# Unnormalised queries with their scale carried by the Exp, and a causal mask added by VectorE: one change to a two-block kernel

## The chip, the cores and the metric

The program runs on the 8 cores of one Trainium2 chip. Each core has TensorE (PE), VectorE (DVE), ScalarE (ACT), GpSimd (POOL) and SyncE (SP, which here only starts transfers). All cores compute the whole first block; in the second block each core computes the outputs of its own 128 tokens. The metric is the device time in microseconds of the slowest core.

## The reference, cut to what matters

The first block is a hybrid layer. From the normalised input it projects a Fourier branch, a gate and attention heads; the second block has a retention and a latent attention side by side, an output projection, a gated feed-forward layer and a gated embedding. Four pieces bear on the change:

```python
def attention_branch(q, k, v, q_g, k_g, cos, sin, n_tok):      # first block, 8 query heads, 2 key heads, HEAD_DIM 64
    q = apply_rope(rmsnorm(q, q_g), cos, sin)
    k = apply_rope(rmsnorm(k, k_g), cos, sin)
    ...                                                        # gqa_block per 128 queries

def gqa_block(q_blk, k, v):
    s = jnp.einsum('bkgqd,bksd->bkgqs', q_blk, k).astype(jnp.float32) * (HEAD_DIM ** -0.5)
    p = jax.nn.softmax(s, axis=-1)
    return jnp.einsum('bkgqs,bksd->bkgqd', p.astype(v.dtype), v)

def mla_causal(q, k, v):                                       # second block, 8 heads of 96
    ...
        s = jnp.einsum('bhqd,bhkd->bhqk', qi, kt).astype(jnp.float32) * scale
        s = jnp.where(mask[None, None], s, -1e30)
        pr = jax.nn.softmax(s, axis=-1).astype(vt.dtype)
```

`rmsnorm(q)` divides a query of 64 numbers by the root of its mean square plus EPS. RoPE is linear, so the divisor is one factor per query and head on a whole row of scores.

## The kernel before, in words

It is written by hand, without a scheduler: each engine has its own program, in which the order of the instructions is fixed, and counts of semaphores (`vec`, `acted`, `psum`, `pooled`) say what an instruction waits for. fp32 products are made of a high and a low fp32r part. PSUM has four pairs of banks, PS[A] to PS[D], in the profile psa to psd.

**Heads of the first block** (`pe_heads`, `act_heads`, `dve_heads`; 86 to 168 us). PE projects the key tile (j = 0), the values, four query tiles (j = 1 to 4, two heads each) and then the gates with `project` (L466). For each tile ACT copies the product to `raw1` and squares it (`act_head_in`, L746 to L754); PE sums the squares per head and token into 16 columns (`pe_head_sums`, L507); DVE makes the mean (L809), ACT the root (L761), DVE the reciprocal (L514). ACT then repeats each of these 16 numbers 64 times (`repeat`, L522), PE transposes the result in eight blocks (`pe_head_spread`, L532), and DVE, having applied gain and RoPE (`dve_turn`, L792 to L800), multiplies by it (`dve_head_out`, L828). `pe_gate(m)` waits for `dve_gate(m - 2)` (L902). Between gates 1 and 2 DVE runs `dve_fold` (L928 to L945), the folding of the Fourier input.

**Attention of the first block** (`pe_attention` and its fellows; about 270 to 470 us). It has 64 units of 128 queries by 1024 keys, in 16 groups of four. Per unit PE makes the scores (L1200, L1201) in psa or psb; DVE takes their maximum (L1362) and makes of it the negative bias of the Exp (L1365), which is joined with the maximum over the 16 meta keys; ACT runs the Exp with an accumulated sum (L1274); PE transposes the result, three units later (L1213); ACT and DVE copy it as high and low part (L1288, L1385). Per group PE makes 17 pairs of value products in thirds (L1244), the first of which waits for ACT's copies of the last output (L1336, L1340). The meta keys' scores are copied by ACT (L1304) and finished by DVE (L1353, L1356); POOL subtracts the bias (`pool_meta_x`, L1442), ACT runs their Exp (L1279), and POOL splits the result (L1465, L1468). POOL also stages the next queries (L1157, L1166) and multiplies outputs (L1455 to L1489).

**Latent attention of the second block** (`pe_mla` and its fellows; about 720 to 782 us). Per head h PE makes the scores of 128 queries by 1024 keys in psa, in two halves (L2205), and adds the mask to each half with a bf16 product of the identity (`EYEB`) and the mask (`MSKB`) (L2207). DVE takes the maximum (L2399) and the bias (L2401), ACT the Exp from psa to `PX` (L2377), PE transposes it (L2218), ACT and DVE copy it (L2385, L2393), PE multiplies by the values (L2226). The scores of head h + 1 wait for the Exp of head h. `FILL` lists what PE does behind the transposes of each head: retention scores `s` (L2243), outputs `o` (L2253), keys `k` (L2141), value products `v`. In between ACT and DVE split weights into parts (L1693, L1699).

## Time and profile before

| | us |
|---|---|
| median of 3 runs | 923.89 (923.31 to 923.91) |
| the profiled execution | 924.24 |
| span of its slowest core (core 6), granted TensorE clock 0.992 | 922.4 |
| spans of the others | 918.9 to 921.3, clock 0.991 to 0.996 |
| PE busy | 900.2 (98%) |
| DVE busy | 648.3 (70%) |
| ACT busy | 484.3 (53%) |
| POOL busy | 229.0 (25%) |

A busy share is an average over stages; what matters is who is waited for in each. The views that answer this are the chain of work that ended last (followed back from the last instruction to what released it), the busy times by stretch, and the timeline of one engine, where a bracket behind an instruction tells how long the engine had idled and what ended that. In the chain "issue" is time in which nothing shown is waited for. "PEld" is the weight load, which overlaps the matmuls.

### The profile page before, as it was taken

What the parts mean: (1) busy time and instruction counts of PE and PEld (TensorE: products, weight loads), DVE (VectorE), ACT (ScalarE), POOL (GpSimd) and SP (SyncE); (2) the same over time, 40 slices, a digit from 0 to 9 for tenths busy, and PEclk for the clock granted to TensorE, in tenths of its full rate; (3) what the DMA queues carried; (4) which work ended last, traced back from release to release, by engine and by line L of the source; (5) the groups of instructions that cost most, each with busy time, mean ns of one, the idle gap of its engine ahead of it and who ended that gap; (6) DMA issues with size and microseconds to landing.
All of it is one profiled execution on the core that took longest, in us unless ns stands there. A gap on an engine that the chain in (4) does not pass through costs nothing.

```text
span 922.4 us, 12418 instructions; the slowest of 8 cores (918.9 to 922.4 us)
## 1 busy us (share of the span) xinstructions
PE 900.2 (98%) x4756; PEld 758.8 (82%) x4762; DVE 648.3 (70%) x907; ACT 484.3 (53%) x797; POOL 229.0 (25%) x183
## 2 busy tenths in 40 slices
PE   7999999999999999999999999999999999999997
PEld 6999888788877888888768887899888788787876
DVE  5614475744389999999876587847557645899996
ACT  6301224021338999989863343346227535787784
POOL 0304523334213566566430013004022200000000
PEclk8999999999999999999999999999999999999999
DMA  8401111011300000000035621132018519799992
GB/s 249 163 24 27 43 47 46 23 46 47 115 1 1 1 1 1 1 2 1 1 94 180 205 72 49 28 92 69 24 41 240 160 36 307 222 340 323 338 324 77
DMA packets 28714, 93.65 MB, mean 102 GB/s; under 512 B 3248, under 2 KB 6064, under 8 KB 28656
## 3 DMA queue, kind: packets, MB, share of 16 engines
q1 hardware_dynamic: 27008, 89.28, 30.9%
q10 hardware_dynamic: 1648, 3.59, 1.4%
q8 instruction: 38, 0.62, 0.3%
q14 instruction: 20, 0.16, 0.1%
HBM read 92.33 MB, written 0.52 MB: 101 GB/s over the span
## 4 chain that ended last, share of the span: by engine, by line
PE 85%; DVE 8%; ACT 3%; DMA 2%; issue 1%; SPq 0%; ACTq 0%; DVEq 0%
PE psb L466 13%; PE psa L466 12%; PE psa L1718 8%; PE psd L1244 7%; PE psb L1718 7%; PE psc L1213 6%; PE psa L1891 2%; PE psb L1891 2%; DVE ul L1699 2%; PE psd L1718 2%; PE psa L2205 2%; PE psa L1201 2%; PE psa L1200 2%; PE psb L1200 1%; PE psb L1201 1%; DMA row_b_ple<-rows 1%
## 5 line engine op out<-in xcount | busy, mean ns | idle before, releaser
L1699 DVE TENSOR_TENSOR ul<-uraw,uh 128x1024 fp32r<-128x1024 f32 (+1 forms) x97 | 114.3, 1222 | 22.2 <-ACT uh L1693 22.0
L1693 ACT ACTIVATE uh<-uraw 128x1024 fp32r<-128x1024 f32 (+1 forms) x109 | 107.2, 1035 | 5.5 <-DMA uraw<-blocks 5.4
L1385 DVE TENSOR_TENSOR ptl<-psc,pth 128x512 fp32r<-128x512 f32 x128 | 82.2, 684 | 7.5 <-ACT pth L1288 7.3
L1699 POOL TENSOR_TENSOR ul<-uraw,uh 128x1024 fp32r<-128x1024 f32 (+1 forms) x12 | 31.1, 2599 | 195.7 <-ACT uh L1693 195.6
L1288 ACT ACTIVATE pth<-psc 128x512 fp32r<-128x512 f32 x128 | 69.7, 595 | 17.9 <-PE psc L1213 17.8
L485 POOL TENSOR_TENSOR wh<-wraw,one 128x1024 fp32r<-128x1024 f32 x16 | 31.9, 1992 | 164.0 <-PE psa L466 47.7
L1213 PE MATMUL psc<-sqc,pb 128*128 128x128 f32 x512 | 68.1, 275 | 2.3 <-DVE ptl L1385 1.1
L1213 PEld LDWEIGHTS psc<-sqc,pb 128*128 128x128 f32 x512 | 57.4, 140 | 9.3 <-ACT pth L1288 2.7
L1244 PE MATMUL psd<-pth,vs 128*128 128x512 f32 x128 | 51.6, 403 | 1.2 <-ACT ot L1340 1.2
L1244 PE MATMUL psd<-ptl,vs 128*128 128x512 f32 x128 | 50.4, 394 | 0.0
L488 POOL TENSOR_TENSOR wl<-wraw,wh 128x1024 fp32r<-128x1024 f32 x16 | 40.2, 2511 | 1.3
L1362 DVE TENSOR_REDUCE tiny<-psb 128x1 f32<-128x1024 f32 x32 | 38.9, 1216 | 0.0
L1362 DVE TENSOR_REDUCE tiny<-psa 128x1 f32<-128x1024 f32 x32 | 38.9, 1215 | 0.0
L494 ACT ACTIVATE wh<-wraw 128x1024 fp32r<-128x1024 f32 x16 | 16.9, 1057 | 38.7 <-PE psa L466 17.3
L1274 ACT ACTIVATE pb<-psa,tiny 128x1024 f32<-128x1024 f32 x32 | 35.8, 1119 | 0.1
L1274 ACT ACTIVATE pb<-psb,tiny 128x1024 f32<-128x1024 f32 x32 | 35.8, 1119 | 0.1
L466 PE MATMUL psa<-xh,wh 128*128 128x512 f32 (+1 forms) x112 | 35.2, 396 | 0.0
L466 PE MATMUL psb<-xh,wh 128*128 128x512 f32 (+1 forms) x112 | 34.5, 389 | 0.0
L466 PE MATMUL psa<-xl,wh 128*128 128x512 f32 (+1 forms) x112 | 34.4, 388 | 0.0
L466 PE MATMUL psa<-xh,wl 128*128 128x512 f32 (+1 forms) x112 | 34.2, 386 | 0.0
L466 PE MATMUL psb<-xl,wh 128*128 128x512 f32 (+1 forms) x112 | 33.9, 383 | 0.0
L466 PE MATMUL psb<-xh,wl 128*128 128x512 f32 (+1 forms) x112 | 33.7, 382 | 0.0
(682 smaller groups left out, 2500.7 us busy)
## 6 DMA issues: line engine op xcount, KB each, us to landing
uraw<-blocks SPq DMA_DIRECT2D x102, 512.0 KB, 15.7
wraw<-slabs SPq DMA_DIRECT2D x34, 512.0 KB, 3.8
x<-xT SPq DMA_DIRECT2D x8, 520.0 KB, 12.5
h<-xT SPq DMA_DIRECT2D x8, 512.0 KB, 10.8
uraw<-blocks SPq DMA_DIRECT2D x7, 384.0 KB, 3.0
rmask<-rmask ACTq DMA_DIRECT2D x4, 512.0 KB, 5.4
uraw<-blocks SPq DMA_DIRECT2D x4, 288.0 KB, 2.7
ct<-dft SPq DMA_DIRECT2D x1, 780.0 KB, 5.2
```

What stands on the lines that cost most here:

```text
L466: t = e.matmul(o, lhsT=weights[:, blk * P:blk * P + m], rhs=xx(kt, c0, cn), start=n == 0, stop=n == total - 1, skip_group_check=True)
L488: e.tensor_tensor(WL[j][:, :], RAW[:, j, :], WH[j][:, :], SUB).then_inc(*pooled.up(("split", s)))
L1213: t = e.transpose(PS[C][:, h, kt * P:kt * P + P], PB[u % 4][:, c:c + P], SQC[:, 0, :])
L1244: t = e.matmul(PS[Dp][:, 1, :], lhsT=VS1[s][:, kt, :], rhs=rh, start=n == 0, stop=n == 16, skip_group_check=True)
L1274: e.activation(PB[v][:, :], both(u % 2), ACT.Exp, scale=scale1, bias=NB1[:, w:w + 1], accum_out=RSA1[:, w:w + 1]).then_inc(*acted.up(("exp ...
L1288: e.activation(PTH[g % 2][:, 4 * h:4 * h + 4, v * P:v * P + P], PS[C][:, h, :].rearrange("p (k q) -> p k q", q=P), ACT.Copy).then_inc(*act ...
L1362: e.tensor_reduce(MXM[:, v:v + 1], both(u % 2), AX.X, MAX).then_inc(*vec.up(("max", u)))
L1385: e.tensor_tensor(PTL[g % 2][:, 4 * h:4 * h + 4, v * P:v * P + P], PS[C][:, h, :].rearrange("p (k q) -> p k q", q=P), PTH[g % 2][:, 4 * h: ...
L1693: e.activation(uh(u)[:, 0:w], URAW[raw_place(u)][:, 0:w], ACT.Copy).then_inc(*acted.up(("unit high", u)))
L1699: e.tensor_tensor(ul(u)[:, 0:w], URAW[raw_place(u)][:, 0:w], uh(u)[:, 0:w], SUB).then_inc(*done.up(("unit low", u)))
L1718: t = e.matmul(o, lhsT=tok, rhs=wt[:, x * w + c0:x * w + c0 + cn], start=n == 0, stop=n == total - 1, skip_group_check=True)
L1891: t = e.matmul(PS[(A, B)[h % 2]][:, b, :], lhsT=w, rhs=x[:, kt, b * HALF:b * HALF + HALF], start=n == 0, stop=n == 23, skip_group_check=True)
```

## The change

It has two parts that have nothing to do with each other.

1. **The queries of the first block are not normalised.** Repeat, spread and product (L522, L532, L828) stay for the keys alone. The reciprocal root of each query and head is kept in `RQ`, its negative in `RQN`, both 128 x 4 x 16; ACT's root has the scale 64 in it, so that 1/8 is included. The Exp of the attention takes `RQ` as its scale, one value per partition, in place of an immediate; the bias is (maximum x `RQN`), with the larger of the two maxima. The meta scores are kept unscaled, and POOL multiplies them by `RQ` before it adds the bias: two instructions in place of one. Waits for "heads" become waits for "head mean" or "minus rstd".
2. **The mask of the latent attention is added by DVE.** The bf16 products on PE go. One `tensor_tensor_reduce` on DVE reads the scores from PSUM and the mask from SBUF, writes their sum to `PX` and gives its maximum. The Exp then works in place on `PX`. The scores of head h + 1 wait for the maximum of head h instead of its Exp; the wait for PE's transposes of head h - 2, which frees `PX`, moves from ACT to DVE. The cast of the identity to bf16 goes.

```diff
         def act_head_norm(e, j):
             e.wait_ge(*vec.on(("head mean", j)))
             if j >= 1:
-                e.wait_ge(*psum.on(("head spread", j - 1)))
...
+                e.activation(mean_squares(j), mean_squares(j), ACT.Sqrt, scale=float(HD)
+                             ).then_inc(*acted.up(("head root", j)))
+                return
...
         def pe_head_sums(e, j):
             if j >= 2:
-                e.wait_ge(*vec.on(("heads", j - 2)))
+                e.wait_ge(*vec.on(("heads", 0) if j == 2 else ("head mean", j - 2)))
...
         def dve_head_rstd(e, j):
...
+            e.reciprocal(RQ[:, j - 1, :], RQ[:, j - 1, :]).then_inc(*vec.up(("head rstd", j)))
+            e.wait_ge(*vec.on(("head rstd", j)))
+            e.tensor_scalar(RQN[:, j - 1, :], RQ[:, j - 1, :], -1.0, None, MUL).then_inc(*vec.up(("minus rstd", j)))
...
         def pe_heads(e):
-                if j >= 2:
-                    pe_head_spread(e, j - 2)
+                if j == 2:
+                    pe_key_spread(e)
                 pe_head_sums(e, j - 1)
             pe_gate(e, 0)
-            pe_head_spread(e, 3)
             pe_head_sums(e, 4)
             pe_gate(e, 1)
-            pe_head_spread(e, 4)
...
+        def query_rows(x, g):
+            tile, s, c0 = g // 4, (g // 2) % 2, 8 * (g % 2)
+            return x[:, tile, c0 + s:c0 + 8:2]
+
+        def query_scale(x, u):
+            tile, s, qt = u // 16, (u // 8) % 2, u % 8
+            return x[:, tile, 2 * qt + s:2 * qt + s + 1]
...
-            e.activation(PB[v][:, :], both(u % 2), ACT.Exp, scale=scale1, bias=NB1[:, w:w + 1],
+            e.activation(PB[v][:, :], both(u % 2), ACT.Exp, scale=query_scale(RQ, u), bias=NB1[:, w:w + 1],
...
-            e.tensor_scalar(NB1[:, w:w + 1], MXM[:, v:v + 1], -scale1, MXT[:, w:w + 1], MUL, ALU.min
+            e.tensor_scalar(NB1[:, w:w + 1], MXM[:, v:v + 1], MXT[:, w:w + 1], query_scale(RQN, u), MAX, MUL
...
-            e.tensor_tensor(PM[g % 2][:, :, :], meta_scores(g), NB1[:, w].unsqueeze(2).to_broadcast([P, 4, META]), SUB
+            e.tensor_tensor(PM[g % 2][:, :, :], meta_scores(g), query_rows(RQ, g).unsqueeze(2).to_broadcast([P, 4, META]),
+                            MUL).then_inc(*pooled.up(("meta scaled", g)))
+            e.wait_ge(*pooled.on(("meta scaled", g)))
+            e.tensor_tensor(PM[g % 2][:, :, :], PM[g % 2][:, :, :], NB1[:, w].unsqueeze(2).to_broadcast([P, 4, META]), ADD
...
         def pe_mla_scores(e, h):
-                e.wait_ge(*vec.on("mask"))
             else:
-                e.wait_ge(*acted.on(("mla exp", h - 1)))
+                e.wait_ge(*vec.on(("mla max", h - 1)))
             for b in range(2):
-                o = PS[A][:, b, :]
-                e.matmul(o, lhsT=QM[0:MQK, h, :], rhs=KM[h % 4][0:MQK, b * HALF:b * HALF + HALF], start=True, stop=False,
-                         skip_group_check=True)
-                t = e.matmul(o, lhsT=EYEB[:, :], rhs=MSKB[:, b * HALF:b * HALF + HALF], start=False, stop=True,
-                             skip_group_check=True)
+                t = e.matmul(PS[A][:, b, :], lhsT=QM[0:MQK, h, :], rhs=KM[h % 4][0:MQK, b * HALF:b * HALF + HALF],
+                             start=True, stop=True, skip_group_check=True)
...
         def act_exp(e, h):
             e.wait_ge(*vec.on(("mla bias", h)))
...
-            e.activation(PX[h % 2][:, :], both(A), ACT.Exp, scale=mla_scale, bias=MBIAS[:, h:h + 1],
+            e.activation(PX[h % 2][:, :], PX[h % 2][:, :], ACT.Exp, scale=mla_scale, bias=MBIAS[:, h:h + 1],
...
         def dve_mla_bias(e, h):
             e.wait_ge(*psum.on(("mla s", h)))
-            e.tensor_reduce(MMAX[:, h:h + 1], both(A), AX.X, MAX).then_inc(*vec.up(("mla max", h)))
+            if h >= 2:
+                e.wait_ge(*psum.on(("mla turned", h - 2)))
...
+            e.tensor_tensor_reduce(out=PX[h % 2][:, :], in0=both(A), in1=MSKB[:, :], scale=1.0, scalar=-3e38, op0=ADD,
+                                   op1=MAX, accum_out=MMAX[:, h:h + 1]).then_inc(*vec.up(("mla max", h)))
```

The order of the instructions on PE at two places. In the heads, between two query projections (`tmp_72` is the repeated factor, `tmp_70` the squares), before:

```order
L466 MATMUL psa<-xh,wl_53 128x512 x2
L532 MATMUL psd<-sqc,tmp_72 128x128 x8
L507 MATMUL psc<-sqc,tmp_70 128x2 x8
L466 MATMUL psb<-xh,wh_51 128x512 x2
L466 MATMUL psb<-xl,wh_51 128x512 x2
```

and at the same place after:

```order
L467 MATMUL psa<-xh,wl_53 128x512 x2
L508 MATMUL psc<-sqc,tmp_70 128x2 x8
L467 MATMUL psb<-xh,wh_51 128x512 x2
L467 MATMUL psb<-xl,wh_51 128x512 x2
```

Only the eight transposes are gone, here and at three further places; the sums stay between the same products.

In the latent attention, the scores of head 1 (`km` are the keys, `qm` the queries, `px` the exponentials of head 0, `kt` and `qt` the retention's keys and queries), before:

```order
L2233 MATMUL psb<-sqc,rot_202 128x128 x4
L2205 MATMUL psa<-km_225,qm 128x512
L2207 MATMUL psa<-mskb,eyeb 128x512
L2205 MATMUL psa<-km_225,qm 128x512
L2207 MATMUL psa<-mskb,eyeb 128x512
L2218 MATMUL psc<-sqc,px_229 128x128 x8
L2243 MATMUL psb<-qt,kt_199 128x128 x4
```

and after:

```order
L2231 MATMUL psb<-sqc,rot_204 128x128 x4
L2205 MATMUL psa<-km_226,qm 128x512 x2
L2216 MATMUL psc<-sqc,px_230 128x128 x8
L2241 MATMUL psb<-qt,kt_201 128x128 x4
```

The mask products are gone and nothing else has moved. On DVE, between the maxima of heads 6 and 7 (`pt` is the copy of head 5's transposes, `gnd` is the centring of the retention, `ul` the unit split), before:

```order
L2393 TENSOR_SCALAR pt_232<-psc 128x512
L2494 TENSOR_REDUCE scal<-psb 128x4
L2496 TENSOR_SCALAR scal<-scal 128x4
L2498 TENSOR_TENSOR gnd<-psb,scal 128x512
L1699 TENSOR_TENSOR ul_168<-uraw_148,uh_167 128x1024
L2399 TENSOR_REDUCE scal<-psa 128x1
L2401 TENSOR_SCALAR scal<-scal 128x1
```

and after:

```order
L2386 TENSOR_SCALAR pt_233<-psc 128x512
L2492 TENSOR_REDUCE scal<-psb 128x4
L2494 TENSOR_SCALAR scal<-scal 128x4
L2496 TENSOR_TENSOR gnd<-psb,scal 128x512
L1701 TENSOR_TENSOR ul_170<-uraw_150,uh_169 128x1024
L2397 ISA px_231,scal<-psa,mskb 128x1024
L2397 ISA scal 128x1
L2400 TENSOR_SCALAR scal<-scal 128x1
```

The maximum's place in DVE's row stays behind the unit split; it is now an operation in two instructions, the second of them 128x1.

## Rows read from the trace of the kernel before

**Rows 1.** The page: the chain that ended last, shares of the span by engine.
```profile
PE 85%; DVE 8%; ACT 3%; DMA 2%; issue 1%; SPq 0%; ACTq 0%; DVEq 0%
```

**Rows 2.** Stretches: from:to length, busy us (instructions) of PE, PEld, DVE, ACT, POOL, clock, DMA.
```profile
86.00:168.00 82.00, 82.00 (x411) 68.46 (x410) 42.41 (x45) 20.73 (x29) 30.71 (x15) 0.98 0.13 39
...
290.00:455.00 165.00, 164.98 (x985) 139.17 (x983) 153.73 (x285) 150.34 (x297) 98.19 (x107) 1.00 0.00 1
720.00:782.00 62.00, 61.35 (x397) 49.99 (x401) 34.38 (x53) 30.09 (x52) 2.77 (x1) 1.00 0.54 166
```

**Rows 3.** The chain of waits, heads: start us, us, engine, tile, line.
```profile
167.40 0.87 PE psc L532 x8
...
192.66 11.13 PE psa L466 x48
```

**Rows 4.** DVE's timeline: start us, us, line, operation, tiles, [idle before].
```profile
170.90 3.21 DVE L928 TENSOR_TENSOR fe<-ft 128x2084 f32<-128x2084 f32 x1
...
190.70 1.23 DVE L902 SCALAR_TENSOR_TENSOR gt<-psa,gt 128x1024 f32<-128x1024 f32 x1 [1.09 <-ACT psa L891]
```

**Rows 5.** Single lines of ACT and DVE: ns min/median/max, or mean on the page.
```profile
L748 ACT ACTIVATE tmp<-psb x2: 1007/1008/1008, 115.0 to 144.1; 128x1024 f32<-128x1024 f32 x2
L1973 ACT ACTIVATE cth<-psd,cols x1: 1107/1107/1107, 655.0 to 655.0; 128x1024 fp32r<-128x1024 f32 x1
L1274 ACT ACTIVATE pb<-psa,tiny 128x1024 f32<-128x1024 f32 x32 | 35.8, 1119 | 0.1
L522 ACT ACTIVATE tmp<-tok x5: 1055/1057/1061, 99.9 to 157.8; 128x1024 f32<-128x1024 f32 x5
L1365 DVE TENSOR_SCALAR tiny<-tiny x64: 212/214/217, 264.4 to 457.1; 128x1 f32<-128x1 f32 x64
L2401 DVE TENSOR_SCALAR scal<-scal x8: 153/153/155, 722.3 to 777.8; 128x1 f32<-128x1 f32 x8
```

**Rows 6.** One group of the attention: chain of waits, then ACT's timeline.
```profile
371.96 1.63 PE psd L1244 x6
375.82 1.39 PE psd L1244 x6
...
368.40 1.09 ACT L1288 ACTIVATE pth<-psc 128x512 fp32r<-128x512 f32 x2 [0.15 <-PE psc L1213]
...
371.22 0.59 ACT L1340 ACTIVATE ot<-psd 64x512 f32<-64x512 f32 x1
```

**Rows 7.** The chain of waits at the attention's opening.
```profile
280.67 1.21 ACT pb L1274 x2
```

**Rows 8.** POOL's and ACT's timelines, the meta keys of the same group.
```profile
371.84 0.29 POOL L1442 TENSOR_TENSOR pm<-smc,tiny 128x64 f32<-128x64 f32 x1 [1.48 <-issue]
...
377.04 0.24 ACT L1279 ACTIVATE pm<-pm 128x64 f32<-128x64 f32 x1
```

**Rows 9.** Latent attention, heads 6 and 7: chain of waits, then one of DVE's timeline.
```profile
771.07 0.23 PE psa L2207
...
771.32 1.24 DVE scal L2399
...
779.25 1.09 PE psc L2218 x8
...
774.95 1.23 DVE L1699 TENSOR_TENSOR ul<-uraw,uh 128x1024 fp32r<-128x1024 f32 x1
```

**Rows 10.** DVE's timeline, a unit split while POOL works.
```profile
717.86 2.65 DVE L1699 TENSOR_TENSOR ul<-uraw,uh 128x1024 fp32r<-128x1024 f32 x1 [0.67 <-ACT uh L1693]
```

**Rows 11.** Timelines of ACT and PE, head 4.
```profile
762.67 1.19 ACT L2163 ACTIVATE km<-psd 64x512 f32<-64x512 f32 x2
...
763.91 0.49 PE L2141 MATMUL psd<-cth,uh 128*128 128x512 f32 x1
```

**Rows 12.** Timelines of DVE and PE, head 0.
```profile
731.06 0.68 DVE L2410 TENSOR_TENSOR smt<-psb,rmask 128x512 f32<-128x512 f32 x1
...
732.10 1.05 PE L2243 MATMUL psb<-qt,kt 128*128 128x128 f32 x8
```

More of the change, by code:

```diff
@@ L771, in pe_head_sums, with pe_key_spread @@
             if j >= 2:
[L772 removed]
+                e.wait_ge(*vec.on(("heads", 0) if j == 2 else ("head mean", j - 2)))
             token_sums(e, norm_pair[j], sqt, SQC[:, 2, 0:P:HD], 2, ("head sums", j), meta=j == 0, bank=j % 2)
[L775 to L780 removed]
+        def pe_key_spread(e):
+            e.wait_ge(*acted.on(("head repeat", 0)))
+            spread(e, C, rsk[:, 0:T], ("head spread", 0), meta=Dp)
         def dve_turn(e, j):
             w, g = (L, "k_g") if j == 0 else (T, "q_g")
[L785 removed]
+            t1 = TMP[2] if j == 0 else Q1[:, j - 1, :]
             e.wait_ge(*acted.on(("head in", j)))
@@ L799, in dve_turn @@
             e.wait_ge(*vec.on(("turned", j)))
-            e.tensor_tensor(t1[:, 0:w], t1[:, 0:w], t2[:, 0:w], ADD).then_inc(*vec.up(("sum turned", j)))
+            e.tensor_tensor(t1[:, 0:w], t1[:, 0:w], t2[:, 0:w], ADD).then_inc(*vec.up(("heads", j) if j else "key turned"))
         def dve_head_rstd(e, j):
@@ L805, in dve_head_rstd @@
             e.wait_ge(*psum.on(("head sums", j)))
-            if j >= 1:
-                e.wait_ge(*acted.on(("head repeat", j - 1)))
             two = (lambda x: x.rearrange("p (c w) -> p c w", w=2))
-            t = e.scalar_tensor_tensor(out=two(TOK[:, 0:16]), in0=two(PS[pair][:, j % 2, 0:16]), scalar=1.0 / HD,
+            t = e.scalar_tensor_tensor(out=two(mean_squares(j)), in0=two(PS[pair][:, j % 2, 0:16]), scalar=1.0 / HD,
                                        in1=EX[:, 0:8].unsqueeze(2).to_broadcast([P, 8, 2]), op0=MUL, op1=ADD)
@@ L815, in dve_head_rstd, with dve_key_out @@
             e.wait_ge(*acted.on(("head root", j)))
-            token_reciprocal(e, 2, ("head rstd", j), meta=j == 0)
-        def dve_head_out(e, j):
-            pair, out, t1 = norm_pair[j], K1 if j == 0 else Q1[:, j - 1, :], turned_in(j)
-            e.wait_ge(*vec.on(("sum turned", j)))
-            e.wait_ge(*psum.on(("head spread", j)))
-            if j == 0:
-                e.tensor_tensor(K1[:, T:L], t1[:, T:L], PS[Dp][:, 0, 0:META], MUL)
-                out = K1[:, 0:T]
-            if j == 4:
-                e.wait_ge(*vec.on(("heads", 3)))
-            e.tensor_tensor(out, t1[:, 0:T], both(pair), MUL).then_inc(*vec.up(("heads", j)))
+            if j == 0:
+                token_reciprocal(e, 2, ("head rstd", 0), meta=True)
+                return
+            e.reciprocal(RQ[:, j - 1, :], RQ[:, j - 1, :]).then_inc(*vec.up(("head rstd", j)))
+            e.wait_ge(*vec.on(("head rstd", j)))
+            e.tensor_scalar(RQN[:, j - 1, :], RQ[:, j - 1, :], -1.0, None, MUL).then_inc(*vec.up(("minus rstd", j)))
+        def dve_key_out(e):
+            e.wait_ge(*vec.on("key turned"))
+            e.wait_ge(*psum.on(("head spread", 0)))
+            e.tensor_tensor(K1[:, T:L], t1[:, T:L], PS[Dp][:, 0, 0:META], MUL)
+            e.tensor_tensor(K1[:, 0:T], t1[:, 0:T], both(C), MUL).then_inc(*vec.up(("heads", 0)))
         def pe_heads(e):
@@ L906, in pe_mixes @@
         def pe_mixes(e):
-            e.wait_ge(*vec.on(("heads", 4)))
+            e.wait_ge(*vec.on(("head mean", 4)))
             e.wait_ge(*landed["wf"].on("all"))
@@ L924, in dve_fold @@
         def dve_fold(e):
-            e.wait_ge(*vec.on(("heads", 4)))
+            e.wait_ge(*vec.on(("minus rstd", 4)))
             e.tensor_tensor(FE[:, :, 0:NM], FT[:, :, 0:NM], FT[:, :, L:L - NM:-1], ADD)
@@ L1278, in act_meta_exps @@
             e.wait_ge(*pooled.on(("meta x", g)))
-            e.activation(PM[g % 2][:, :, :], PM[g % 2][:, :, :], ACT.Exp, scale=-1.0).then_inc(*acted.up(("meta exp", g)))
+            e.activation(PM[g % 2][:, :, :], PM[g % 2][:, :, :], ACT.Exp).then_inc(*acted.up(("meta exp", g)))
         def act_parts(e, u):
@@ L1303, in act_meta_scores @@
                 e.wait_ge(*pooled.on(("meta x", g - 2)))
-            e.activation(meta_scores(g), meta_product(0), ACT.Copy, scale=-scale1).then_inc(*acted.up(("meta s high", g)))
+            e.activation(meta_scores(g), meta_product(0), ACT.Copy).then_inc(*acted.up(("meta s high", g)))
         def act_attention(e):
```

44 lines of the change are left out of this document (15 added, 29 removed).

## The prediction

> **What bounds the kernel now.** The head of the page comes first: PE makes 85% of the chain that ended last, DVE 8% [rows 1]. The stretches by stage then tell where a saved TensorE microsecond counts [rows 2]. In the head stretch, 86 to 168 us, PE is busy for all of it and DVE for half; in the attention, 290 to 455, PE is again full while DVE and ACT stand at 93% and 91%; in the latent attention, 720 to 782, PE is busy 61.35 of 62 us and DVE about half. So work taken off PE is worth nearly its whole length, until another engine is reached. I read the chain of waits for what PE does in a row, then the timelines of DVE, ACT and POOL for who is next.
>
> The sum goes against the profiled execution, 924.24 us with a span of 922.4 us, of which the chain is a part. The median of the runs shown is 923.89, so 0.35 us is taken off at the end.
>
> **Head stretch, removed from PE.** A spread of eight 128x128 transposes stands in the chain at 0.87 us [rows 3]. The keys' one stays, the four of the queries go: 4 x 0.87 = 3.48 us. The sums of squares stay. DVE's four query products and ACT's four repeats also go, and DVE gets four negations of 128x16, no larger than the reciprocals ahead of them; DVE is at half load there, so neither counts.
>
> One place gives a little back. Gate product 4 on PE starts at 192.66 and needs DVE's gate 2, which runs from 190.70 to 191.93 behind the long fold of the Fourier input [rows 4]. The fold starts at 170.90, 3.50 us after PE's gate product 1 ends (167.40 [rows 3]). In between lie gate_scaled, ACT's Tanh and the gate; the dropped query product lay beneath that Tanh, so the fold still starts 3.5 us behind gate product 1. But PE gets from there to gate product 4 in 25.26 - 0.87 = 24.39 us, while DVE's gate ends at 191.93 - 167.40 = 24.53. A wait of 0.14, with the hand-over about 0.2 us. The stretch gives 3.48 - 0.2 = 3.3 us.
>
> **Attention, work added.** Three prices are at stake. (1) Each of the 64 Exp now has a scale read from a [128,1] operand besides the bias. An activation of 128x1024 out of PSUM takes 1008 ns with no such operand (L748), 1107 with one as scale (L1973), and the Exp with one as bias 1119 [rows 5]. No row has two. The bounds are 0 and 0.1 us; I take 0.09, since either kind alone costs 0.1.
> The Trainium skill (ScalarE: Activation LUTs, What ACT_TABLE_LOAD costs) says that each [128,1] pointer operand adds about 93 ns to an ACTIVATE; for one operand this trace agrees (99 and 111 ns), for two no row shows it. By that rule this part costs what I take; without it the forecast would be 1.5 us lower.
> (2) The bias instruction on DVE gets a second such operand: with one it takes 214 ns, with none 153 [rows 5], so 0 to 0.06 us more. (3) POOL does one more 128x64 operation per group, 0.29 us [rows 8].
>
> Does ACT's 0.09 reach PE? PE's first value product of a group takes 1.63 us for six matmuls where the next six take 1.39: a wait of 0.23 us, ended by ACT's copy L1340 at 371.22 + 0.59 [rows 6]. That wait closes a path: transposes on PE, ACT's two copies of them from 368.40 (after 0.15 us idle), one Exp, two copies of the output bank until 371.81, PE at 371.96. The path holds one Exp, and PE's own work beside it is already the shorter side; 0.09 us more on ACT makes the wait 0.32. ACT's idle ahead of it starts it afresh, so one Exp per group counts, not four; PE has such a wait in 15 groups: 15 x 0.09 = 1.35 us. At the opening, about 273.7 to 281.9 us, the chain goes through DVE's three maxima and biases and one Exp; at the end through another Exp [rows 7]: 3 x 0.06 + 2 x 0.09 = 0.35 us. Together 1.7 us (bounds 0 and 1.7).
>
> POOL's extra operation is covered: the present one ends at 372.13, and ACT needs its result at 377.04 [rows 8]. What queues behind it on POOL (staging of queries, output products, the meta parts that PE turns in the next group) had idle time in each group, 1.48 us there. If that cover were gone, it would cost at most 16 x 0.29 = 4.6 us.
>
> **Latent attention, removed from PE.** Two bf16 mask matmuls per head, 0.22 to 0.23 us each in the chain [rows 9], so 0.45 us per head. For heads 0 to 6 PE does not wait before the scores, and all is gained: 7 x 0.45 = 3.15 us. The scores of head h+1 now wait for the maximum of head h instead of its Exp, which is earlier.
>
> What DVE does instead: the 128x1024 maximum (1.23 us) becomes one fused operation with the mask as second input and the sum written to SBUF. No row shows it. The compiled order has two instructions for it, the second 128x1. Lower bound: a plain two-input operation on PSUM and SBUF of this size takes 1.23 us, like the maximum [rows 4, 9], so nothing. Upper bound: a 128x1024 row of DVE at 2.65 us [rows 10] (beside a POOL operation), plus a tiny one: 1.6 us more. I take 0.15 us more: same stream, and a 128x1 step like the bias step of 0.15 us [rows 5]. Exp now reads SBUF instead of PSUM: 1057 against 1008 ns, 0.05 us more [rows 5].
>
> Where the DVE and ACT path comes through: (a) head 4. PE takes the second half of the keys' product at 763.91 right when ACT's copy ends (762.67 + 1.19) [rows 11]; behind DVE's unit split the maximum starts 0.12 late once PE is 0.45 faster, so the loss is 0.12 + 0.15 + 0.05 = 0.3 us. (b) The last head. Count from the end of the scores of head 6, X = 771.30 [rows 9]. Now PE turns head 7 at 779.25, X + 7.95, through the wait for Exp 6. Afterwards PE has the scores of head 7 ready at X + 4.3, but DVE first has the centring and a unit split: it started at 774.95 and ended at 776.18, X + 4.9. The fused operation (1.38), bias (0.18), Exp with accumulator read (1.27) follow: X + 7.7, plus 0.15 for head 6's own fused operation: X + 7.9. So the last head gains nothing. Sum: 3.15 - 0.3 = 2.85, less 0.1 for hand-overs: 2.75 us.
>
> **Behind it** all moves together: the transfers of the norms' rows are requested after the last head, and the weights stream starts from the same events. The dropped cast of the identity lies at the stage's start, where DVE next waits for ACT's splits.
>
> Sum: 924.24 - 3.3 + 1.7 - 2.75 = 919.9 us, and 919.5 against the median.
>
> **Rivals.** *Free operands.* If the second pointer operand overlaps the first, the attention costs nothing: 919.5 - 1.7 = 917.8, and with a fused operation no longer than the maximum 917.3. For it: nothing shows two operands adding up. Against: each alone shows its full 0.09.
> *The fused operation is slow.* Call its excess over 1.23 us e. It enters three times in full (head 4, and twice at the last head) and, beyond 0.36 us, twice more: in heads 0 and 1 the second retention scores on PE wait for DVE's product behind it, which now ends at 731.74, 0.36 us before PE asks [rows 12]. From my e = 0.15, the gain of 4.4 is used up at 3(e - 0.15) + 2(e - 0.36) = 4.4, e = 1.1, an operation of 2.3 us, near two passes over the data. For e from 0.74 to 1.48 it is no change, 922.0 to 925.7.
> *Slower.* The same mechanism from e = 1.5 on, 2.7 us in all. At the split of 2.65 us with a tiny step, e = 1.57, the time is 926.2. For it: the operation is of a kind that this kernel has nowhere. Against: the 2.65 us row ran beside POOL, whose last work there ends near 723 us.
> *The savings don't arrive.* PE could stop at the weights' splits in the head stretch. Against: POOL is busy 30.71 of 82 us there [rows 2] and splits one product ahead. It would give all of the 3.3 us back, 922.8.
>
> **How the numbers follow.** Main case 0.63: 919.5, own range 918.3 to 920.7. Free operands 0.17: 917.8. Slow fused operation within 0.2% of now 0.09. Slower 0.07. Savings that don't arrive 0.02, and 0.02 for small mixtures on the faster side. 0.2%, 1.85 us, is about what a measurement can tell from no change. Faster 0.82, same 0.11, slower 0.07. The granted clock adds scatter: the slowest core had 0.992, two others 0.996. The range 916.8 to 922.5 holds the main case, the free operands and the milder part of the slow ones.
>
> **What would show it.** PE's transposes L532 down from five groups to one; a wait of PE near 192 us of 0.1 to 0.3; Exp of the attention 1.21 us instead of 1.12, and PE's first value product at 1.7 instead of 1.63, with ACT ahead of it; the same attention work taking about 1.2 us longer than the 165 us between 290 and 455; the fused operation at about 1.25 with a short second piece; PE waiting about a microsecond for Exp 7. I am wrong if the fused operation is beyond 1.6 us, or if DVE, at 93%, falls behind in the attention, in which case that stretch would hold fewer matmuls by more than 1 in 100.

## The result, and the profile after

| | before | changed |
|---|---|---|
| median, us | 924.48 (10 runs) | 920.44 (10 runs) |
| ratio | | 0.9953, 95% interval 0.9942 to 0.9964 |
| profiled execution, us | 924.24 | 919.69 |
| span of its slowest core, us | 922.4 (core 6) | 917.9 (core 4, clock 0.991) |
| spans of the others, us | 918.9 to 921.3 | 913.1 to 917.5 |

The changed kernel is 0.47% faster; the whole interval lies beyond the 0.2% that can be told from no change. The medians are over all runs, the ratio leaves out one run before and two of the changed kernel that were in a slower state (1018 to 1034 us, the cores of one die or both at a lower granted clock).

To see where the time went I took the start of the same PE instruction on every core, in both traces, and the median over the eight cores of the distance between two such starts. Where the granted clock is full and no transfer is waited for, such a length differs between cores by some hundredths of a microsecond, so tenths can be read:

| stretch on PE, us | before | changed | difference | forecast |
|---|---|---|---|---|
| first sums of squares to the product of the mixes (four query spreads in it) | 80.78 | 77.31 | -3.47 | -3.48 |
| mixes to the first Fourier product (gate product 4 in it) | 57.68 | 58.15 | +0.47 | +0.2 |
| first transposes of the attention to the first value product | 12.76 | 13.01 | +0.25 | +1.7 with the next |
| first value product to the last product of that line | 184.86 | 186.16 | +1.30 | |
| latent attention, scores 0 to scores 1 | 8.05 | 7.96 | -0.09 | -0.45 |
| scores 1 to the transposes of head 7 | 52.47 | 49.55 | -2.92 | -2.3 |
| sum | | | -4.46 | -4.33 |

The prediction rounds the same terms to -4.35. What the table leaves out is either equal in both or differs between the cores of one run: from the last value product to scores 0 it takes 246.5 to 248.1 us before and 246.5 to 248.4 after, so lengths there say nothing about tenths.

First the page: the chain's shares by engine, which was [rows 1] before.

```profile
PE 76%; DVE 13%; ACT 6%; issue 3%; DMA 2%; POOL 1%; ACTq 0%; SPq 0%; DVEq 0%; POOLq 0%
```

PE fell from 85% to 76% of the chain. The engines behind it were close before; the change took work from the first and gave some to the others. The stretches, shifted by 3 us for the first two and 4 for the last, answer to [rows 2]:

```profile
83.00:165.00 82.00, 82.00 (x400) 68.51 (x400) 47.54 (x48) 16.50 (x25) 30.56 (x15) 0.98 0.13 39
287.00:452.00 165.00, 164.00 (x977) 138.30 (x977) 155.05 (x283) 154.35 (x295) 100.61 (x119) 1.00 0.00 1
716.00:778.00 62.00, 61.39 (x399) 50.70 (x398) 36.67 (x62) 32.22 (x54) 4.82 (x2) 1.00 0.56 177
```

In the attention PE is now idle for 1 us of 165 and does 977 matmuls where it did 985; DVE and ACT stand at 94%. The idle time is PE's stop at the first value product. ACT's single lines, then one group in the chain of waits, against [rows 5] and [rows 6]:

```profile
L1273 ACT ACTIVATE pb<-psa,tiny,rq x32: 1200/1211/1217, 261.6 to 453.2; 128x1024 f32<-128x1024 f32 x32
```

```profile
369.26 0.23 PE psa L1200
369.50 0.08 issue
369.58 1.63 PE psd L1243 x6
...
373.45 1.39 PE psd L1243 x6
```

The Exp takes 1211 ns instead of 1119, 92 ns more. The first product of the group takes 1.63 us as before, but 0.08 us of "issue" now stands ahead of it, where the kernel before has none. In the heads the chain now passes through DVE to gate product 4 (DVE's timeline, then PE's; [rows 3, 4]):

```profile
183.81 1.73 DVE L937 COPY wbd<-psc 64x256 f32<-64x256 f32 x4
185.57 1.23 DVE L888 TENSOR_TENSOR gt<-psa,rs 128x1024 f32<-128x1024 f32 x1
187.90 1.23 DVE L894 SCALAR_TENSOR_TENSOR gt<-psa,gt 128x1024 f32<-128x1024 f32 x1 [1.09 <-ACT psa L883]
```

```profile
189.18 0.73 PE L467 MATMUL psa<-xh,wh 128*128 128x512 f32 x2 [0.19 <-DVE gt L894]
```

The wait is there and is 0.19 us. In the chain of waits the whole product behind it takes longer too:

```profile
189.18 11.41 PE psa L467 x48
200.58 11.13 PE psb L467 x48
```

11.41 against 11.13: PE pays 0.28 us for starting again, beside the 0.19 in the bracket. Together that is the 0.47 of the table. More than half of the 0.28 is overlap that the stop undoes: in the stream a matmul shows 0.39 us and the next starts 0.23 us after it, and the bracket counts only from the end of the last one, so 0.16 us stand in no bracket. Last the latent attention: the fused operation's two instructions, and PE ahead of the last head's transposes ([rows 9]).

```profile
L2397 DVE CUSTOM_DVE_ANT_0 px<-psa,mskb x8: 1218/1224/1225, 719.9 to 772.4; 128x1024 f32<-128x1024 f32 x8
L2397 DVE DVE_READ_ACCUMULATOR2_ANT scal<- x8: 82/83/85, 721.0 to 773.5; 128x1 f32 x8
```

```profile
775.14 1.09 PE L2216 MATMUL psc<-sqc,px 128*128 128x128 f32 x8 [0.61 <-ACT px L2370]
```

Adding the mask, writing the sum and taking its maximum costs DVE what the maximum alone did, and 83 ns for reading the result. On the path even these 83 ns don't count, because the read overlaps the end of the operation. DVE's timeline at head 6, before and after:

```profile
771.32 1.22 DVE L2399 TENSOR_REDUCE scal<-psa 128x1 f32<-128x1024 f32 x1 [2.33 <-PE psa L2207]
772.58 0.15 DVE L2401 TENSOR_SCALAR scal<-scal 128x1 f32<-128x1 f32 x1
```

```profile
767.58 1.22 DVE L2397 CUSTOM_DVE_ANT_0 px<-psa,mskb 128x1024 f32<-128x1024 f32 x1 [1.89 <-PE psa L2205]
768.73 0.08 DVE L2397 DVE_READ_ACCUMULATOR2_ANT scal<- 128x1 f32 x1
768.84 0.15 DVE L2400 TENSOR_SCALAR scal<-scal 128x1 f32<-128x1 f32 x1
```

From the start of the operation to the start of the bias step it is 1.26 us in both (over all heads 1.26 before, 1.26 to 1.27 after).

### The profile page after: what moved, and what is told of

Its sections match the earlier page's. It is cut to its first block, busy times and chain, and to the rows that moved or that the text cites. A ratio compares the mean times of both kernels' runs of the same rounds, so it can differ in the third digit from the quotient of the medians.

```text
span 917.9 us, 12330 instructions; the slowest of 8 cores (913.1 to 917.9 us)
## 1 busy us (share of the span) xinstructions
PE 895.9 (98%) x4714; PEld 755.4 (82%) x4714; DVE 651.9 (71%) x914; ACT 485.9 (53%) x793; POOL 232.2 (25%) x199
## 4 chain that ended last, share of the span: by engine, by line
PE 76%; DVE 13%; ACT 6%; issue 3%; DMA 2%; POOL 1%; ACTq 0%; SPq 0%; DVEq 0%; POOLq 0%
PE psb L467 11%; PE psa L467 11%; PE psb L1720 8%; PE psa L1720 7%; PE psd L1243 6%; PE psc L1212 4%; DVE ul L1701 2%; PE psa L1893 2%; PE psb L1893 2%; PE psd L1720 2%; PE psa L2205 1%; ACT uh L1695 1%; PE psd L2224 1%; ACT pb L1273 1%; PE psb L728 1%
## 5 line engine op out<-in xcount | busy, mean ns | idle before, releaser
L1695 ACT ACTIVATE uh<-uraw 128x1024 fp32r<-128x1024 f32 (+1 forms) x109 | 107.2, 1034 | 5.7 <-DMA uraw<-blocks 5.6
L1273 ACT ACTIVATE pb<-psa,tiny,rq 128x1024 f32<-128x1024 f32 x32 | 38.8, 1211 | 0.3
L1273 ACT ACTIVATE pb<-psb,tiny,rq 128x1024 f32<-128x1024 f32 x32 | 38.7, 1211 | 0.3
L1243 PEld LDWEIGHTS psd<-pth,vs 128*128 128x128 f32 x128 | 24.0, 188 | 12.9 <-DVE tiny L1364 7.5
```

Source lines behind the costliest of these rows:

```text
L1243: t = e.matmul(PS[Dp][:, 1, :], lhsT=VS1[s][:, kt, :], rhs=rh, start=n == 0, stop=n == 16, skip_group_check=True)
L1273: e.activation(PB[v][:, :], both(u % 2), ACT.Exp, scale=query_scale(RQ, u), bias=NB1[:, w:w + 1], accum_out=RSA1[:, w:w + 1]).then_inc(*ac ...
L1695: e.activation(uh(u)[:, 0:w], URAW[raw_place(u)][:, 0:w], ACT.Copy).then_inc(*acted.up(("unit high", u)))
```

## The experiments

Lengths are those of the table above. The theory after the result: part 1 gains 3.47 and loses 0.47 at gate product 4 and 1.30 in the attention, the latter through ACT's path to PE's first value product; part 2 gains about 3. Rivals: DVE's or POOL's added work makes the attention's loss; the parts lean on each other; the latent attention is saved by something other than a cheap operation.

### One part alone

e1 has the hunks on the heads and the first attention alone; e2 has the others alone, of which this is the core:

```diff
-            e.tensor_reduce(MMAX[:, h:h + 1], both(A), AX.X, MAX).then_inc(*vec.up(("mla max", h)))
...
+            e.tensor_tensor_reduce(out=PX[h % 2][:, :], in0=both(A), in1=MSKB[:, :], scale=1.0, scalar=-3e38, op0=ADD,
+                                   op1=MAX, accum_out=MMAX[:, h:h + 1]).then_inc(*vec.up(("mla max", h)))
```

> Part 1 alone: the queries are not normalised and the Exp carries their scale; the latent attention has its mask products on TensorE as before. Starts are compared as medians over the eight cores. My theory: the Fourier products start 2.9 us earlier than in the kernel before (3.48 us of transposes gone, 0.4 to 0.5 us lost at gate product 4), the attention gives 1.5 us back (PE's first value product of a group waits for ACT, whose Exp is 0.09 us longer), and from there to the end nothing moves: 1.4 us faster, 923.1 against 924.5. Rival (the two parts lean on each other, through what is loaded and split between them): the gain of this part alone is 0, or over 2.5 us.

> Part 2 alone: the mask is added by the fused operation on DVE, the queries are normalised as before. My theory: nothing moves up to the latent attention; there the last transposes start 2.95 us earlier, and the FFN another 0.5 us earlier, because the rows of the norms are requested earlier and no longer end last: 3.4 us faster, 921.1 against 924.5. Rival (the half microsecond behind the latent attention belongs to the shift by part 1, or to nothing that the change does): 2.9 us faster, 921.6, and the rows still end last on some cores.

Part 1: 923.41 us, ratio 0.9989 (0.9980 to 0.9998); its lengths are 77.31, 58.15, 13.00 and 186.19, the latent attention's 52.47 as before. Part 2: 920.97 us, ratio 0.9961 (0.9948 to 0.9974); 80.77, 57.68, 12.76 and 184.91, and 49.55. Each of these stretches has, to 0.05 us, the length that it has in the changed kernel or before, as the part in question says. In them the parts are independent, and part 2 makes two thirds of the gain (3.0 of 4.5 us). The half microsecond between the output projection (w_o) and the FFN, which I had given to part 2, was wrong: the length from the last turn of the mixture (L2532, L2530 after) to the FFN's first transposes is 13.65 before, 13.58 in the changed kernel and in part 1, 13.75 in part 2. It is scatter between cores, in which the norms' rows sometimes land last. By the medians of their times part 1 gained 1.2 us, where 1.4 was forecast, and part 2 3.65, where 3.4 was.

### What the attention lost

e3, against the changed kernel, and then e5, in `pool_meta_x`. What e3 leaves out is the scale per query, so its result is not the reference's:

```diff
-                e.activation(mean_squares(j), mean_squares(j), ACT.Sqrt, scale=float(HD)
+                e.activation(mean_squares(j), mean_squares(j), ACT.Sqrt, scale=float(HD) * 2.0 ** 20
...
-            e.activation(PB[v][:, :], both(u % 2), ACT.Exp, scale=query_scale(RQ, u), bias=NB1[:, w:w + 1],
+            e.activation(PB[v][:, :], both(u % 2), ACT.Exp, scale=2.0 ** -13, bias=NB1[:, w:w + 1],
```

```diff
-            e.tensor_tensor(PM[g % 2][:, :, :], meta_scores(g), query_rows(RQ, g).unsqueeze(2).to_broadcast([P, 4, META]),
-                            MUL).then_inc(*pooled.up(("meta scaled", g)))
-            e.wait_ge(*pooled.on(("meta scaled", g)))
+            for x in range(2):
+                e.tensor_tensor(PM[g % 2][:, :, :], meta_scores(g), query_rows(RQ, g).unsqueeze(2).to_broadcast([P, 4, META]),
+                                MUL).then_inc(*pooled.up(("meta scaled", g, x)))
+                e.wait_ge(*pooled.on(("meta scaled", g, x)))
```

> The changed kernel, but the Exp of the first attention takes an immediate (2^-13) as its scale in place of one value per partition, and ACT's root of the mean squares has 2^20 more in its scale, so that all exponents stay small; what is left out is the scale per query, so the weights of that attention are not the reference's. DVE's bias step keeps its two operands, POOL its second operation. My theory: the Exp takes 1.12 us again instead of 1.21, PE's first value product of a group 1.63 instead of 1.7, and the attention gives back 0.1 to 0.4 us instead of 1.5: 919.2 against 920.4 for the changed kernel. Rival (the loss is DVE's longer bias step, 0.06 us per unit on an engine at 94%, or POOL's second operation): the Exp is shorter but the attention still gives back 1.2 to 1.5 us, 920.4.

> The changed kernel with POOL's scaling of the meta scores done twice, so three POOL operations per group where the kernel before has one and the changed kernel two. My theory: POOL's idle time covers it; the attention gives back 1.5 us as in the changed kernel, at most 0.4 more: 920.4 to 920.8. Rival (POOL's second operation is part of what the attention lost, through the staging of the queries queued behind it): each further operation costs what the second one would have, up to 0.37 us in each of 16 groups, so 1 to 6 us more: 921.5 to 926.

With the immediate the Exp is back at its old time:

```profile
L1273 ACT ACTIVATE pb<-psa,tiny x32: 1108/1119/1125, 260.4 to 450.8; 128x1024 f32<-128x1024 f32 x32
```

DVE's bias step stays as long as in the changed kernel, 273 ns instead of 214:

```profile
L1364 DVE TENSOR_SCALAR tiny<-tiny,rqn x64: 272/273/277, 260.0 to 452.9; 128x1 f32<-128x1 f32 x64
```

The attention takes 184.85 us, as before (184.86), with this longer bias step and POOL's second operation still in it. So the second operand of the Exp is the whole loss of 1.30 us. The time was 918.28, ratio 0.9938. The opening stays at 13.00, so its 0.25 us isn't the Exp's, and it is 13.00 with a third POOL operation too (e5). It is DVE's: PE stops there for DVE's low parts, and four bias steps, 0.06 us longer each, stand ahead of the last of these. DVE's timeline (core 4) from the first maximum to that copy, before and in the changed kernel:

```profile
271.87 1.22 DVE L1362 TENSOR_REDUCE tiny<-psb 128x1 f32<-128x1024 f32 x1
...
281.88 1.28 DVE L1385 TENSOR_TENSOR ptl<-psc,pth 128x512 fp32r<-128x512 f32 x2
```

```profile
270.42 1.22 DVE L1361 TENSOR_REDUCE tiny<-psb 128x1 f32<-128x1024 f32 x1
...
280.68 1.28 DVE L1384 TENSOR_TENSOR ptl<-psc,pth 128x512 fp32r<-128x512 f32 x2
```

The distance is 10.01 us before and 10.26 after. That is read from the timelines; no run gives the bias step its old length.

POOL three times: attention 186.13 us, the same as with two; ratio 0.9964 (0.9933 to 0.9994). POOL's timeline shows the pair of scalings in what was idle time:

```profile
381.28 0.67 POOL L1442 TENSOR_TENSOR pm<-smc,rq 128x64 f32<-128x64 f32 x2 [2.20 <-issue]
382.03 0.29 POOL L1445 TENSOR_TENSOR pm<-pm,tiny 128x64 f32<-128x64 f32 x1
```

The kernels e5 to e8 ran on a chip that granted less clock in the late stages (the kernel before took 941.13 us there), so their times are read as ratios and their lengths from the stretches at full clock.

### The gate's wait

In e4 `dve_wbd` is the end of `dve_fold`, from the memset of `WBD` on, and it stands elsewhere:

```diff
             for m in range(2, 8):
                 dve_gate_scaled(e, m)
                 dve_gate(e, m)
+                if m == 3:
+                    dve_wbd(e)
```

> The changed kernel with the last piece of DVE's fold (the memset of wbd and the four copies into it, 2.7 us) moved behind gate 3. My theory: the 0.4 to 0.5 us that the heads lose at gate product 4 are DVE's lateness behind the fold; DVE's gate 2 ends 2.7 us earlier, PE has no wait there, and the Fourier products start 3.35 us earlier than in the kernel before instead of 2.9: 0.4 us faster than the changed kernel, 920.0. Rival (the loss is elsewhere, in the hand-overs between sums and gates): no change from 920.4.

The length with gate product 4 in it is 57.69 us again. In the chain of waits none of DVE stands between the gate products, and gate product 4, the second line here, takes 11.13; the 11.33 ahead of it is the product behind the mixes, which takes as long in the kernel before:

```profile
176.90 11.33 PE psb L467 x48
188.23 11.13 PE psa L467 x48
199.36 11.13 PE psb L467 x48
```

The 0.46 us were DVE's lateness behind the fold, and they can be had for nothing. The time was 918.58, ratio 0.9938 (0.9926 to 0.9950), 1.9 us below the 920.44 of the changed kernel. Only 0.46 of that belongs to the edit; the changed kernel itself gave 919.33 at another time (below), so kernels timed at different times can't be told apart within about a microsecond.

### A slow fused operation

e6, in `dve_mla_bias` of the changed kernel:

```diff
-            e.tensor_tensor_reduce(out=PX[h % 2][:, :], in0=both(A), in1=MSKB[:, :], scale=1.0, scalar=-3e38, op0=ADD,
-                                   op1=MAX, accum_out=MMAX[:, h:h + 1]).then_inc(*vec.up(("mla max", h)))
-            e.wait_ge(*vec.on(("mla max", h)))
+            for x in range(2):
+                e.tensor_tensor_reduce(out=PX[h % 2][:, :], in0=both(A), in1=MSKB[:, :], scale=1.0, scalar=-3e38, op0=ADD,
+                                       op1=MAX, accum_out=MMAX[:, h:h + 1]).then_inc(*vec.up(("mla max", h, x)))
+                e.wait_ge(*vec.on(("mla max", h, x)))
```

> The changed kernel with the fused mask and maximum done twice for each head, so an operation of about 2.6 us (e = 1.4 us over the maximum of before; the changed kernel has e = 0.08). By the formula of my prediction the latent attention loses 3 x 1.32 for head 4 and the last head, and 2 x (1.4 - 0.36) for the retention scores of heads 0 and 1: 6.0 us, 926.4, slower than the kernel before. Rival (fewer places feel it, the last head alone): 2.6 us, 923.0. Rival (every head does): 8 x 1.31 = 10.5 us, 930.9.

Scores 1 to the last transposes: 55.52 us, 5.97 more than the changed kernel, where the formula said 6.0. The time is lost where the formula has it: 1.08 us each from scores 1 to 2 and from 2 to 3, 1.26 from scores 5 to 6, the rest at the last head. The 6.0 took e as 1.4; on the path a second operation adds 1.27 (DVE starts them at 778.68 and 779.95), which makes 5.6, and the rest is 0.17 more than the formula's 0.91 at each of the two places where PE did not stop before. But the ratio was 1.0066 (1.0042 to 1.0089), some 10 us slower than the changed kernel, because the next stretch (from there to the last turn of the mixture, L2532) took 11.47 instead of 7.72. PE's timeline:

```profile
777.91 1.90 PE L2224 MATMUL psd<-mv,pt 128*128 128x64 f32 x16
782.69 1.09 PE L2216 MATMUL psc<-sqc,px 128*128 128x128 f32 x8 [2.89 <-ACT px L2370]
783.62 3.09 PE L2224 MATMUL psd<-mv,pt 128*128 128x64 f32 x16
```

and the stretches around it (from:to length, busy us of PE, PEld, DVE, ACT, POOL, clock, DMA):

```profile
770.00:782.00 12.00, 9.73 (x64) 7.47 (x62) 9.79 (x18) 6.05 (x15) 0.00 (x0) 1.00 0.99 333
782.70:792.00 9.30, 9.30 (x49) 8.62 (x49) 3.61 (x7) 3.02 (x5) 0.00 (x0) 0.63 0.05 21
```

PE waited 2.89 us for the last Exp, and then was granted 0.63 of its clock until about 792: the same 16 matmuls take 3.09 us instead of 1.90. In e5, on the same chip, the stretch takes 7.72 us and the clock is 1.00 from 776 to 788, so it isn't the chip alone. That the wait brings the lower clock is read from their order and from this comparison; no run varies the wait alone. The wait's own price is in the formula, the slower clock behind it is not. The sum of both, 9.7, is close to the "every head" rival by its number (10.5) and not by its cause.

### ACT's copies

e7, against the changed kernel, for all groups but the last (`OT2` is 128x512; `sync_shifts` is SP's, ahead of `sync_residual`):

```diff
-                    e.activation(OT[g % 2][mine, :], PS[Dp][rest, 1, :], ACT.Copy, scale=0.5).then_inc(*acted.up(("out low", g)))
-                        e.activation(OT2[mine, :], PS[Dp][mine, 1, :], ACT.Copy, scale=0.5).then_inc(*acted.up(("out", g)))
+                        e.activation(OT2[:, :], PS[Dp][:, 1, :], ACT.Copy, scale=0.5).then_inc(*acted.up(("out", g)))
+        def sync_shifts(e):
+            for g in range(NG - 1):
...
+                e.wait_ge(*acted.on(("out", g)))
+                if g >= 2:
+                    e.wait_ge(*pooled.on(("gated", g - 2)))
+                e.dma_start(OT[g % 2][mine, :], OT2[rest, :]).then_inc(*shifted.up(g))
```

> The changed kernel, but ACT copies the attention's output bank once per group (128x512 in one activation) in place of twice (64x512 each); the half that has to move to other partitions goes by a transfer from SBUF to SBUF that SP starts. My theory: ACT's path ahead of PE's first value product is 0.6 us shorter, the wait of about 0.3 us per group is gone, and a group takes 12.05 us instead of 12.33: 15 x 0.28 = 4.2 us less, the attention ends 2.7 us earlier relative to its start than in the kernel before instead of 1.5 us later: 916.2. Rival (DVE at 94% or POOL, which now waits for the transfer, sets the period once ACT doesn't): 0 to 1.5 us less, 919 to 920.4.

The attention took 180.68 us, 5.5 less than the changed kernel and 4.2 less than before; the ratio was 0.9920 (0.9903 to 0.9937). ACT's timeline has one copy of 128x512 in the time of one of 64x512, and the view of transfers shows SP's (2.2 us from issue to landing):

```profile
364.54 1.21 ACT L1274 ACTIVATE pb<-psa,tiny,rq 128x1024 f32<-128x1024 f32 x1
365.62 0.21 ACT L1274 ACTIVATION_READ_ACCUMULATOR pb<-psa,tiny,rq 128x1 f32 x1
365.72 0.61 ACT L1341 ACTIVATE ot<-psd 128x512 f32<-128x512 f32 x1
...
369.42 1.09 ACT L1288 ACTIVATE pth<-psc 128x512 fp32r<-128x512 f32 x2 [0.82 <-PE psc L1213]
```

```profile
ot<-ot SPq DMA_DIRECT2D x12, 128.0 KB, 2.2
```

```profile
366.89 0.23 PE psa L1201
367.12 1.39 PE psd L1244 x6
```

The first value product now takes 1.39 us like the others and PE doesn't stop; a group takes 12.00 us instead of 12.33. That is 0.33 per group where I had put 0.28, and the last groups, which are short of PE work, gained more. ACT now waits for PE (0.82 us).

### The order at the last head

e8 moves a unit split of DVE behind the maximum and the copy, and one of ACT behind the Exp of the last head:

```diff
                 dve_mla_part(e, h)
+                if h == MH_ - 2:
+                    dve_unit(e, U_W + W_EARLY.index(MH_ - 3))
...
-                if h in W_EARLY[:-1]:
+                if h in W_EARLY[:-1] and h != MH_ - 3:
                     dve_unit(e, U_W + W_EARLY.index(h))
...
                     act_exp(e, h + 1)
+                if h == MH_ - 2:
+                    act_unit(e, U_W + len(W_EARLY) - 1)
...
                     act_gn_squares(e)
-                    act_unit(e, U_W + len(W_EARLY) - 1)
```

> The changed kernel with two unit splits moved in the latent attention: DVE's of 1.23 us from before the fused operation of the last head to behind its bias step, ACT's of 1.04 us from before the last head's Exp to behind it. My theory: PE's wait of 0.61 us for Exp 7 falls to 0.1 to 0.3 and w_o starts 0.4 us earlier: 920.0. Rival (PE's own products for the output projection then wait for the unit, or the second value copies for the split): no gain, or up to 0.5 us of loss.

Scores 1 to the last transposes fell to 49.12 us, 0.43 less, but the next stretch rose from 7.72 to 8.32. ACT's split now stands ahead of the table load and the last copy, and PE waits for that copy:

```profile
775.48 1.04 ACT L1695 ACTIVATE uh<-uraw 128x1024 fp32r<-128x1024 f32 x1
776.53 1.28 ACT L2523 ACT_TABLE_LOAD   x1
777.83 0.30 ACT L2523 ACTIVATE scal<-scal,cols 128x4 f32<-128x4 f32 x1
778.03 0.58 ACT L2379 ACTIVATE pt<-psc 128x512 f32<-128x512 f32 x1
```

```profile
778.86 0.71 PE L1720 MATMUL psc<-uh,pth 128*128 128x512 f32 x2 [0.41 <-ACT pt L2379]
```

One wait was traded for another, 0.17 us the worse. The ratio, 0.9952, is that of the changed kernel. The rival was right, in its second form: the copy behind the moved split, not the unit, was late.

### The version that beats both

e10 is e7 with the edit of e4; e11 is e7 with the immediate of e3; e12 is the changed kernel again, on the same chip.

> The changed kernel with both edits that paid: ACT's single copy of the output bank with the transfer of one half (e7), and the last piece of the fold behind gate 3 (e4). My theory: they are in different stages and add up. From the first sums to the Fourier products 3.47 us less than before and no wait at gate product 4, opening 13.00 us, first to last value product 180.66 us instead of 186.1 in the changed kernel: 5.9 us less than the changed kernel, ratio to before 0.989. Rival (what is gained early is lost again at the weights' landing before the latent attention): at most 0.992.

> The kernel with ACT's single copy (e7), and the Exp's scale an immediate as in e3 (what is left out is the scale per query). My theory: the second operand cost time only through PE's wait for ACT's copies; with that wait gone PE is the bound for 12.00 us a group, and an Exp that is 0.09 us shorter changes the attention by 0 to 0.3 us (the last groups, where ACT ends the waits): 180.4 to 180.7 us. Rival (ACT still sets the period): 1.3 us less, 179.4.

> The changed kernel once more, on the same chip as the two above, for the comparison of e10 with it. Expected: ratio to before 0.9945 to 0.996; the starts of the stages differ from before by the same lengths as in the first profile (heads -3.47, gates +0.46, opening +0.24, attention +1.3, latent attention from scores 1 to transposes 7 -2.92).

| | us | ratio to before (interval) | gate stretch | attention |
|---|---|---|---|---|
| e10 | 914.38 | 0.9894 (0.9880 to 0.9907) | 57.69 | 180.66 |
| e11 | 913.06 | 0.9885 (0.9871 to 0.9898) | 58.13 | 180.45 |
| e12 | 919.33 | 0.9942 (0.9929 to 0.9956) | 58.14 | 186.16 |

e10 is 5 us below the changed kernel and 9.5 below the one before. In lengths its two edits add up (0.45 and 5.50 us); of these 5.95 us, 5.0 arrive in the time. The weights' landing doesn't take the rest back, as the rival had it: from the last value product to scores 1 it is 255.6 us in e10 and in e12 (medians over the cores). The rest is scatter of the slowest core; the median span of the eight cores fell by 5.55 us, from 914.95 to 909.4. The ratio of e12, 0.9942, lies just below the 0.9945 to 0.996 that were expected. The page gives PE back its share of the chain:

```profile
PE 83%; DVE 10%; ACT 3%; issue 2%; DMA 2%; SPq 0%; ACTq 0%; DVEq 0%
```

In e11 the shorter Exp changes the attention by 0.21 us against e10, where it changed it by 1.31 with the two copies in place. The second operand costs time only where ACT closes a wait of PE.

## Why the prediction was right, and where not

The forecast was 919.5 us with a range of 916.8 to 922.5, and 0.82 on faster by over 0.2%. The kernel took 920.44 and 919.33, and the direction and the size are right. Most of its steps stand, but the closeness of the sum is in part luck: it promised 0.27 us too much at gate product 4 and 0.36 at head 0, and too little in the attention (0.15) and from scores 1 on (0.62).

- **Four spreads, 4 x 0.87 = 3.48.** Measured 3.47. PE was the bound for the whole stretch, and the rival in which the savings stop at the weights' splits did not come.
- **Gate product 4, "about 0.2 us".** The place, the fold and the waiting engine were right, and e4 shows it by taking them away. The size was 0.47: I counted the lateness of DVE (0.14) and a hand-over, not what PE loses by starting again, 0.28 us on the product behind it. A restart of nearly that size stood in [rows 6] as 1.63 against 1.39, where I had read the whole 0.24 as waiting time; PE's timeline shows no idle time at that place.
- **The second operand on the Exp, 0.09 us, once per group.** Measured 92 ns, and 1.30 us in the attention against 15 x 0.09 = 1.35. e3 gives all of it back. The sign that I gave for it was off: the first value product stays at 1.63 us, and the 0.08 stands ahead of it. The rival of free operands, to which I gave 0.17, falls. The Trainium skill (ScalarE: Activation LUTs, What ACT_TABLE_LOAD costs) puts each [128,1] pointer operand of an ACTIVATE at about 93 ns; for the second one this trace agrees, with 92 ns.
- **The opening and the end, 0.35.** The opening lost 0.25, but e3 shows that the Exp has no part in it, as I had said it would; by DVE's timelines it is its bias steps alone, four of them and not three. Nothing was lost at the end beyond the 1.30.
- **POOL is covered.** True, and it would be with a third operation (e5).
- **The fused operation, e = 0.15.** The added busy time is 0.08: 1224 ns, within 0.01 us of the maximum, and 83 ns. On the path e is at most 0.01: 1.26 us to the bias step before, 1.26 to 1.27 after. The slow cases, 0.16 of chance together, rested on the nearest rows of the trace and were far off.
- **Head 4 loses 0.3.** Scores 5 to scores 6 shrank from 11.15 to 10.79, 0.36 of the 0.45 saved: the loss was 0.1. With e = 0.00 my own sum gives 0.17.
- **"The last head gains nothing."** This step failed. From the transposes of head 5 to those of head 7 the time fell from 8.13 to 7.76. The path was the right one, PE does wait for Exp 7, but only 0.61 us and not one. My X + 7.9 has the fused operation's 0.15 in it twice; the scores of head 6 end at X = 767.54 now, and PE turns head 7 at 775.14, X + 7.6, as the same sum gives without them. DVE's timeline has the last head's operation at X + 4.85, where I had 5.05:

```profile
772.39 1.22 DVE L2397 CUSTOM_DVE_ANT_0 px<-psa,mskb 128x1024 f32<-128x1024 f32 x1
```

- **Head 0 gains all of its 0.45.** This failed as well. Scores 0 to scores 1 took 8.05 or 8.06 us on seven cores before, and takes 7.64 to 8.57 now. PE's timeline of core 3 shows what it waits for:

```profile
721.78 0.50 PE L1720 MATMUL psb<-uh,noh 128*128 128x512 f32 x1 [0.25 <-POOL ul L1701]
...
724.99 0.66 PE L2231 MATMUL psb<-sqc,rot 128*128 128x128 f32 x4 [0.19 <-DVE rot L2420]
```

and ACT's says what the splits wait for:

```profile
718.19 1.06 ACT L1695 ACTIVATE uh<-uraw 128x1024 fp32r<-128x1024 f32 x1 [2.20 <-DMA uraw<-blocks]
720.12 1.06 ACT L1695 ACTIVATE uh<-uraw 128x1024 fp32r<-128x1024 f32 x1 [0.87 <-DMA uraw<-blocks]
```

PE comes sooner to weights whose transfers don't land sooner. Either part alone shows it: with part 1 (e1) three of eight cores take 8.39 to 9.16 us, with part 2 (e2) the eight take 7.78 to 8.15, where all of the 0.45 would give 7.6. Which cores are hit changes from run to run. I had checked the splits' engines there and not the landing.

Of the slower rival the mechanism was real (e6: 5.97 us for 6.0), but its point of decision was set too late: it left out the clock; with it the next stretch takes 3.75 us more behind a wait of 2.89 us.

## What to carry to other kernels

- When work is taken off the bounding engine, look at once for the engine that closes its next wait: here 0.09 us on ACT cost 1.3 us only because two copies stood between the Exp and PE's next product, and removing one of these copies was worth four times the loss.
- Price each new stop of PE at its bracket plus the restart (0.24 to 0.28 us here), and an avoided stop likewise. Work that one engine does late for no reader, like the last piece of the fold, belongs behind what the bounding engine is waiting for.
- Compare lengths between equal instructions over all cores; where no transfer is waited for they resolve hundredths, the times of whole runs a microsecond.

## What was not expected of the hardware

- The fused add and maximum with a 128x1024 output (1224 ns + 83 ns) delays what follows no more than a plain maximum of that size: 1.26 to 1.27 us from its start to the next, 1.26 for the maximum.
- A stop of PE costs more than its idle time: 11.41 us for 48 matmuls behind a wait of 0.19, 11.13 without; 1.63 for six behind no idle time shown at all, 1.39 in the stream.
- Behind an idle time of 2.89 us in a stretch that was otherwise full (e6), PE's granted clock was 0.63 over the next 9.3 us, so part of it at the lower of its two levels (1.2 instead of 2.4 GHz). Behind the 0.61 us of the changed kernel the same 16 products take 1.90 us, as elsewhere.
- The slowest core sets the time, and it is mostly the one with the lowest mean clock, in 14 of 16 runs of the kernel before that were timed with e1: there the spans of cores at 0.991 averaged 922.7 us, at 0.993 921.1, at 0.996 918.7. In the profiled execution it was core 6 at 0.992, with core 7 at 0.991 shorter; three cores, not the two of the prediction, had 0.996. Which core is slowest changes from run to run.
